# Low parts in place over the raw weight slabs, and a ring of twelve raw slots

## What was changed

`w_lo` loses its four slots and the slab's low part is written over the raw slab that it is computed from; `raw` has 12 slots instead of 8, so the memory is the same (16 slabs). A slot holds what TensorE reads until its last product, so the transfer of slab n waits for `slab_used` of slab n-12. The constants are issued behind slabs 8 and 10 as before.

```diff
-RAW = 8
+RAW = 12
+CONST_AT = 8
@@ buffers
-        raw = sb("raw", [P, RAW, SLAB])
-        w_hi, w_lo = sb("w_hi", [P, RING, SLAB], F32R), sb("w_lo", [P, RING, SLAB], F32R)
+        w_hi = sb("w_hi", [P, RING, SLAB], F32R)
+        w_lo, raw = [], []
+        for s in range(RAW):
+            at = (nc.sbuf_base + 31) // 32 * 32
+            w_lo.append(sb(f"w_lo{s}", [P, SLAB], F32R))
+            raw.append(nc.alloc_sbuf_tensor_at(f"raw{s}", [P, SLAB], F32, offset=at))
@@ sync engine
             for n in range(2, N_SLABS):
                 if n >= RAW:
-                    sp.wait_ge(lo_ready, n - RAW + 1)
-                sp.dma_start(raw[:, n % RAW, :], weights[n]).then_inc(loaded[n % RAW], 16)
-                if n == RAW:
+                    sp.wait_ge(slab_used, n - RAW + 1)
+                sp.dma_start(raw[n % RAW][:, :], weights[n]).then_inc(loaded[n % RAW], 16)
+                if n == CONST_AT:
...
-                if n == RAW + 2:
+                if n == CONST_AT + 2:
@@ scalar engine, split_to
                     if n >= RING:
                         act.wait_ge(slab_used, n - RING + 1)
-                    nc.scalar.activation(w_hi[:, n % RING, :], raw[:, n % RAW, :], ACT.Copy).then_inc(hi_ready, 1)
+                    nc.scalar.activation(w_hi[:, n % RING, :], raw[n % RAW][:, :], ACT.Copy).then_inc(hi_ready, 1)
@@ vector engine, split_to
                     dve.wait_ge(hi_ready, n + 1)
                     s = n % RING
-                    nc.vector.tensor_tensor(w_lo[:, s, :], raw[:, n % RAW, :], w_hi[:, s, :].bitcast(F32),
+                    nc.vector.tensor_tensor(w_lo[n % RAW][:, :], raw[n % RAW][:, :], w_hi[:, s, :].bitcast(F32),
                                             ALU.subtract).then_inc(lo_ready, 1)
@@ tensor engine, three_passes (and every other use of w_lo)
-                nc.tensor.matmul(out, a_hi, w_lo[:, slot, c], start=False, stop=False)
+                nc.tensor.matmul(out, a_hi, w_lo[n % RAW][:, c], start=False, stop=False)
```

More of the change, by code:

```diff
@@ L302, in load_head @@
                 c = slice(i * PIECE, (i + 1) * PIECE)
-                sp.dma_start(raw[:, 0, c], weights[0][:, c]).then_inc(head_loaded[i], 16)
+                sp.dma_start(raw[0][:, c], weights[0][:, c]).then_inc(head_loaded[i], 16)
             load_x(0)
@@ L314, in _ @@
                 c = slice(half * SLAB // 2, (half + 1) * SLAB // 2)
-                sp.dma_start(raw[:, 1, c], weights[1][:, c]).then_inc(signal, 16)
+                sp.dma_start(raw[1][:, c], weights[1][:, c]).then_inc(signal, 16)
             for n in range(2, N_SLABS):
                 if n >= RAW:
-                    sp.wait_ge(lo_ready, n - RAW + 1)
-                sp.dma_start(raw[:, n % RAW, :], weights[n]).then_inc(loaded[n % RAW], 16)
-                if n == RAW:
+                    sp.wait_ge(slab_used, n - RAW + 1)
+                sp.dma_start(raw[n % RAW][:, :], weights[n]).then_inc(loaded[n % RAW], 16)
+                if n == CONST_AT:
                     for dst, src in ((cst[:, :], consts), (pos[:, :], positions), (p_raw[:, :], pT), (gb[:, :, :, :], ln_gb),
@@ L389, in _ @@
                     c = slice(i * PIECE, (i + 1) * PIECE)
-                    nc.scalar.activation(w_hi[:, 0, c], raw[:, 0, c],
+                    nc.scalar.activation(w_hi[:, 0, c], raw[0][:, c],
                                          ACT.Copy).then_inc(head_hi if i < HEAD - 1 else hi_ready, 1)
@@ L394, in _ @@
                 c = slice(half * SLAB // 2, (half + 1) * SLAB // 2)
-                nc.scalar.activation(w_hi[:, 1, c], raw[:, 1, c], ACT.Copy).then_inc(signal, 1)
+                nc.scalar.activation(w_hi[:, 1, c], raw[1][:, c], ACT.Copy).then_inc(signal, 1)
             done[0] = 2
@@ L665, in _ @@
                         dve.wait_ge(hi_ready, 1)
-                    low(w_lo[:, 0, c], raw[:, 0, c], w_hi[:, 0, c], head_lo if i < HEAD - 1 else lo_ready)
+                    low(w_lo[0][:, c], raw[0][:, c], w_hi[:, 0, c], head_lo if i < HEAD - 1 else lo_ready)
             for half, (split, count, signal) in enumerate(((second_hi, 1, second_lo), (hi_ready, 2, lo_ready))):
@@ L669, in _ @@
                 c = slice(half * SLAB // 2, (half + 1) * SLAB // 2)
-                low(w_lo[:, 1, c], raw[:, 1, c], w_hi[:, 1, c], signal)
+                low(w_lo[1][:, c], raw[1][:, c], w_hi[:, 1, c], signal)
             done[0] = 2
@@ L1028, in _, with three_passes @@
         def _(pe):
-            def three_passes(out, a_hi, a_lo, slot, c, start, stop):
-                nc.tensor.matmul(out, a_hi, w_hi[:, slot, c], start=start, stop=False)
-                nc.tensor.matmul(out, a_hi, w_lo[:, slot, c], start=False, stop=False)
-                return nc.tensor.matmul(out, a_lo, w_hi[:, slot, c], start=False, stop=stop)
+            def three_passes(out, a_hi, a_lo, n, c, start, stop):
+                nc.tensor.matmul(out, a_hi, w_hi[:, n % RING, c], start=start, stop=False)
+                nc.tensor.matmul(out, a_hi, w_lo[n % RAW][:, c], start=False, stop=False)
+                return nc.tensor.matmul(out, a_lo, w_hi[:, n % RING, c], start=False, stop=stop)
             def x_slab(n, s, banks, g, width=HALF, refresh=None):
@@ L1049, in x_slab @@
                     last = three_passes(bank[banks[g]][0:TOK[g], 0:width], cols(x_hi, k, g), cols(x_lo, k, g),
-                                        n % RING, slice(kk * width, (kk + 1) * width), k == 0, k == DT - 1)
+                                        n, slice(kk * width, (kk + 1) * width), k == 0, k == DT - 1)
                 return last
@@ L1073, in product @@
                     k, c = 2 * d + kk, slice(kk * D + h * HALF, kk * D + (h + 1) * HALF)
-                    return three_passes(bank[banks[g][h]][0:TOK[g], :], cols(hi, k, g), cols(lo, k, g), n % RING, c,
+                    return three_passes(bank[banks[g][h]][0:TOK[g], :], cols(hi, k, g), cols(lo, k, g), n, c,
                                         start and k == 0, k == 2 * slabs - 1)
@@ L1105, in weights_low @@
                         def weights_low():
-                            return nc.tensor.matmul(out[0:OWN, :], pack_hi[:, k, :], w_lo[:, n % RING, c], start=False, stop=False)
+                            return nc.tensor.matmul(out[0:OWN, :], pack_hi[:, k, :], w_lo[n % RAW][:, c], start=False, stop=False)
                         for product in ((weights_high, weights_low) if k == 0 else (weights_low, weights_high)):
@@ L1172, in first_ffn @@
                                              x_parts[:, k, :, :].rearrange("p s t -> p (s t)"), start=(k == 0), stop=False)
-                            last = nc.tensor.matmul(bank[b][:, 0:WIN], w_lo[:, f % RING, c], x_hi[:, k, :],
+                            last = nc.tensor.matmul(bank[b][:, 0:WIN], w_lo[f % RAW][:, c], x_hi[:, k, :],
                                                     start=False, stop=(k == DT - 1))
@@ L1330, in embedding_products @@
                     for h in range(QUADS):
-                        last = three_passes(bank[(4, 5)[h]][0:MAIN, :], p_hi[:, c], p_lo[:, c], n % RING,
+                        last = three_passes(bank[(4, 5)[h]][0:MAIN, :], p_hi[:, c], p_lo[:, c], n,
                                             slice(kk * D + h * HALF, kk * D + (h + 1) * HALF), kk == 0, kk == PLE_T - 1)
```

## The computation

```python
for i in range(DEPTH):
    x = layer_norm(ALPHA * x + 0.5 * swiglu(x, gate[i, 0], up[i, 0], down[i, 0]))     # d_ff 2816
    mix = attention_and_sgu(x) @ w_out if i == 0 else short_conv_mixer(x)
    x = layer_norm(ALPHA * x + mix)
    x = layer_norm(ALPHA * x + 0.5 * swiglu(x, gate[i, 1], up[i, 1], down[i, 1]))
    x = x + (p[i] @ ple_w_proj[i]) * sigmoid(x @ ple_w_gate[i])
```

## Where the time went without the edit

| | before |
|---|---|
| times of three executions | 633.73, 634.0, 634.76 us |
| span of the profiled execution, slowest core (core 3) | 626.7 us |
| spans of all cores in it | 623.7 to 626.7 us |
| TensorE busy | 593.5 us (95%) |
| VectorE busy | 493.2 us (79%) |
| ScalarE busy | 416.0 us (66%) |
| DMA | 180.09 MB, mean 287 GB/s |
| one slab transfer | 1024 KB, median 14.7 us from issue to landing |
| one high part (ScalarE), one low part (VectorE) | 1910 ns, 2290 ns |
| SyncE, waiting for low parts before a transfer | 491.8 us, 155 times |

### One profiled run, no edit

How to read it: one execution, slowest core, us unless ns; L and a number is a source line. 1 busy time by engine, 2 the same in 40 slices (tenths; PEclk the granted TensorE clock), 3 DMA queues, 4 the chain that set the end, 5 groups by cost and what they waited for, 6 DMA issues and landing times.

```text
span 626.7 us, 7920 instructions; the slowest of 8 cores (623.7 to 626.7 us)
## 1 busy us (share of the span) xinstructions
PE 593.5 (95%) x3120; PEld 419.4 (67%) x3120; DVE 493.2 (79%) x523; ACT 416.0 (66%) x468; POOL 7.2 (1%) x14
## 2 busy tenths in 40 slices
PE   3999999999999979999999899999999899999777
PEld 2999999877668747565656455565765575556454
DVE  3578776744478878988988889888699989889785
ACT  4765665743358767777776777787676777777763
POOL 1001000000000010000000000000000000000000
PEclk9999999999999999999999999999999999999999
DMA  8999986685436536999999999999999999999960
GB/s 223 331 295 324 325 313 211 232 282 177 179 130 206 198 134 239 322 333 338 341 347 335 324 335 352 343 342 326 334 344 340 342 342 324 334 345 348 342 243 18
DMA packets 27973, 180.09 MB, mean 287 GB/s; under 512 B 4893, under 2 KB 5215, under 8 KB 6561
## 3 DMA queue, kind: packets, MB, share of 16 engines
q1 hardware_dynamic: 27937, 179.59, 84.6%
HBM read 179.31 MB, written 0.26 MB: 287 GB/s over the span
## 4 chain that ended last, share of the span: by engine, by line
PE 78%; DVE 10%; DMA 5%; ACT 4%; issue 1%; SPq 1%; DVEq 0%; ACTq 0%
PE bank L1031 20%; PE bank L1033 20%; PE bank L1032 20%; PE bank L1171 9%; DVE w_lo L649 6%; DMA raw<-weights 5%; PE bank L1173 4%; PE bank L1203 2%; ACT w_hi L375 2%; PE bank L1117 2%; PE bank L1066 1%; SPq L303 1%; PE bank L1242 0%; ACT L380 0%; DVE stats_M L760 0%
## 5 line engine op out<-in xcount | busy, mean ns | idle before, releaser
L649 DVE TENSOR_TENSOR w_lo<-raw,w_hi 128x2048 fp32r<-128x2048 f32 x167 | 378.3, 2290 | 67.9 <-ACT w_hi L375 67.7
L375 ACT ACTIVATE w_hi<-raw 128x2048 fp32r<-128x2048 f32 x167 | 314.0, 1910 | 52.8 <-PE bank L1033 34.9
L1031 PE MATMUL bank<-w_hi,x_parts 128*66 128x512 f32 (+3 forms) x392 | 153.5, 392 | 1.7 <-DVE w_lo L649 0.7
L1032 PE MATMUL bank<-w_lo,x_parts 128*66 128x512 f32 (+3 forms) x392 | 152.7, 390 | 0.0
L1033 PE MATMUL bank<-w_hi,x_parts 128*66 128x512 f32 (+3 forms) x392 | 152.7, 390 | 0.0
L1171 PE MATMUL bank<-x_parts,w_hi 128*128 128x388 f32 x352 | 106.8, 373 | 11.6 <-DVE w_lo L654 10.7
L1173 PE MATMUL bank<-x_parts,w_lo 128*128 128x194 f32 x352 | 90.7, 258 | 0.0
L1031 PE MATMUL bank<-w_hi,o_hi 128*66 128x512 f32 (+1 forms) x192 | 76.1, 396 | 3.0 <-DVE o_lo L654 2.3
L1031 PEld LDWEIGHTS bank<-w_hi,x_parts 128*66 128x66 f32 (+1 forms) x392 | 54.6, 139 | 35.8 <-DVE w_lo L649 2.6
L1033 PEld LDWEIGHTS bank<-w_hi,x_parts 128*66 128x66 f32 (+1 forms) x392 | 54.2, 138 | 34.9
L1171 PEld LDWEIGHTS bank<-x_parts,w_hi 128*128 128x128 f32 x352 | 68.1, 194 | 13.0 <-issue 9.4
(11 more groups left out here) (158 smaller groups left out, 395.6 us busy)
## 6 DMA issues: line engine op xcount, KB each, us to landing
raw<-weights SPq DMA_DIRECT2D x167, 1024.0 KB, 14.7
raw<-weights SPq DMA_DIRECT2D x4, 256.0 KB, 8.4
raw<-weights SPq DMA_DIRECT2D x2, 512.0 KB, 9.0
x<-xT SPq DMA_DIRECT2D x2, 388.0 KB, 6.2
sgu_gain<-sgu_gb SPq DMA_DIRECT2D x1, 512.0 KB
spatial_E<-sgu_wT SPq DMA_DIRECT2D x1, 264.0 KB
outT<-x SPq DMA_DIRECT2D x2, 128.0 KB, 2.0
spatial_M<-sgu_wT SPq DMA_DIRECT2D x1, 136.1 KB
```

The lines of the kernel that those rows point to most:

```text
L375: nc.scalar.activation(w_hi[:, n % RING, :], raw[:, n % RAW, :], ACT.Copy).then_inc(hi_ready, 1)
L649: nc.vector.tensor_tensor(w_lo[:, s, :], raw[:, n % RAW, :], w_hi[:, s, :].bitcast(F32), ALU.subtract).then_inc(lo_ready, 1)
L1031: nc.tensor.matmul(out, a_hi, w_hi[:, slot, c], start=start, stop=False)
L1032: nc.tensor.matmul(out, a_hi, w_lo[:, slot, c], start=False, stop=False)
```

## Measured

Change in run time: -1.3%.

The changed kernel takes 625.59 us (median of 4 executions, 624.98 to 627.15) beside 634.38 us for the kernel before (4 executions, 633.73 to 635.11). The ratio is 0.9867, 95% interval 0.9848 to 0.9885: 8.4 us faster by the ratio, 8.8 us by the medians. 629.5 us was predicted, in a range of 627.0 to 633.0; the direction was right, and the size was too small. Medians in this document are of all executions, ratios and intervals of all but the few at a lower granted clock (640 to 692 us), so a gain by the ratio and one by the medians can differ by a microsecond.

What follows compares the result with a forecast made beforehand. The prediction took the saturated weight stream to bound the kernel's end, with TensorE's 5.6 us idle time as the most to win; 634.0 us minus about 4.5 us gave 629.5 us, range 627.0 to 633.0.

Steps and rivals of the forecast that it cites:

- The weight stream sets the end: From 250 us the DMA queues are saturated at 338 GB/s, 3.1 us per slab, and this sets the end.
- The new condition is never later than the old, and wins where the low parts lag: Transfers wait only for TensorE's use of slab n-12, never longer; where low parts lag, up to four more under way.
- One to three slabs, 3 to 9 us of stream, gained when the queues saturate: Low parts' lead is near zero around 232 us, not fully recovered at saturation: one to three slabs, 3 to 9 us.
- Of the idle 5.6 us the low parts' own pace leaves a part: In the last stretch TensorE idles 5.6 of 60 us; only this can be won, less what low parts' pace keeps.
- Sum: 634.0 minus about 4.5 gives 629.5 us: Whole kernel: about 4.5 us of the 5.6 us idle time saved from 634.0 us, giving 629.5 us.
- The slower way: Mixer stage: extra transfers crowd constants and memory accesses, twenty low parts some 0.1 us longer: 636 us; chance of slower 0.05.

## Afterwards

### Why the time fell, and by more than predicted

The main cause of the outcome is the earlier release of the transfers: it lets weight slabs land while the DMA queues had idle time, in the mixer stage of layer 0 before 250 us, and these slabs are spent at the very end, in the last 16 slabs (eleven of the second feed-forward's packed down product and five of the embedding), where the stream had been the pace. With only the old release put back in the changed kernel (the transfer of slab n waits for the low part of slab n-8), everything else kept, it took 631.4 us beside 631.3 for the kernel before (ratio 1.000, interval 0.9983 to 1.0016): the whole gain is the release. Point by point:

- **The weight stream sets the end (right).** With each transfer from slab 64 on bringing only half its bytes, the kernel before took 624.1 us in place of 631.3: the stream cost it 7 to 8 us (ratio 0.987). From the use of slab 152 to the last slab's it needed 48 to 50 us, and 44.2 us without the stream's limit (medians of the 8 cores).
- **The new condition is never later than the old, and wins where the low parts lag (right).** The low part of slab n-8 implied that TensorE had used slab n-12. In the mixer stage the low parts lag: when the low part of slab 43 was written, 6 slabs beyond it had landed before the change and 10 after, more than the old limit of 8 allows, and from 180 to 220 us the queues carried 215 GB/s in place of 173 on one and the same chip.
- **One to three slabs, 3 to 9 us of stream, gained when the queues saturate (right, at and just past its upper end).** On the chip that ran both kernels under the profiler slab 64 landed 10 us earlier (286.7 to 276.4 us), a little over three slabs, and so did slab 157 (573.8 to 563.5 us): the lead is kept for 290 us. In the first pair of traces, not known to be of one chip, it was 7.5 us at slab 64 and 3.5 us at slab 157. It must be built early and kept: with the new release only from slab 64 on the gain was nil (ratio 1.000), with it only up to slab 63 it was 3 us (ratio 0.995), since the old rule then let the queues run short (share 0.96 from 250 to 400 us) and gave part of the lead back.
- **Of the idle 5.6 us the low parts' own pace leaves a part (right in kind).** TensorE idled 1.7 us from 540 to 600 us after the change. Where the changed kernel took 623.0 us, VectorE was busy 19.89 of the 20 us before 600 us: it is the pace there, with 2.29 us for a low part. In the first traced execution of the changed kernel, of 625.0 us, VectorE was busy 18.38 of 20 us with the queues full, and the last 16 slabs took 45.7 us in place of 44.2 (medians), so there the stream still cost some 1.5 us.
- **Sum: 634.0 minus about 4.5 gives 629.5 us (this is the step that failed).** The term that was mis-sized is the idle time that the stream causes, 5.6 us of which 4.5 were to be won; the change won 8.4 to 8.8 us. Two things were missed. First, the 5.6 us came from the traced execution of before, whose slowest core spanned 626.7 us; with the 1.8 us that lie between span and time in every execution that has both, that is an execution of about 628.5 us, and the saving was subtracted from a median of 634.0 us. The 7 us between span and time were in view when the sum was made. On a chip where the kernel before takes 628.8 us the change gains 5.1 us by the ratio and 5.8 us by the medians, not far from the 4.5 forecast; on one where it takes 634.6 us it gains 8.7 and 9.7 us, for the changed kernel takes 623.0 and 624.9 us there. Second, the stretch that was read ended at 600 us. On the slowest core of that trace the last 16 slabs took 50.6 us, 6.4 us more than the 44.2 us without the stream's limit, and TensorE waited another 1.4 us for a low part behind 600 us. So the stream cost some 5 to 6 us on the slowest core in executions of about 628.5 us (its last 16 slabs took 49.4 and 50.6 us), and 7 to 8 us where the kernel before took 631.3 us. Where it took 634 us only the gain of 8 to 10 us was measured.
- **The slower way (did not happen).** Low parts took 2289 ns each, against 2290 before, with more transfers in flight.

What stays open is where an execution of 634 us of the kernel before loses its additional 6 us; none was traced. The nearest trace is of the changed kernel with the old release put back: 632.3 us, slowest core 630.5 us. It is 3.8 us longer than the slowest core of the first trace of the kernel before. Of these, comparing the slowest cores, 1.5 us had been lost when slab 64 was used (303.2 against 301.7 us), another 1.0 us when slab 152 was used (573.9 against 571.4 us), and 1.3 us fell in the last 16 slabs (51.9 against 50.6 us). So a longer execution does not lose its time in the last slabs alone. The stream's pace may be a part of it: between the landings of slabs 64 and 157 a slab took the changed kernel 3.128 us on the chip of 634.6 us and 3.091 us on that of 628.8 us (medians of 8 cores), and 0.037 us over the 104 slabs from 64 to the last are 3.8 us, close to the 3.9 us by which the two gains differ by the medians. This was worked out from one trace on each chip, not isolated.

### What to carry to other kernels

A ring's release can be moved from "the intermediate part is written" to "the last reader is done" at no cost in memory, if the part is written over its source; it pays where the intermediate part is written late, close ahead of its reader, while the queues have idle time, and the slabs gained are worth something only if a later stage is starved by the stream. A deeper ring inside a stretch that is already saturated was worth nothing by itself here (ratio 1.000), but it was needed to keep the lead that had been built before it (with the old release in that stretch 3 us were left). And before idle time of a trace is subtracted from a measured time, put the traced execution's slowest span beside that time: a gap of more than the usual offset (1.8 us here, against the 7 us found) says that the trace shows another case than the one that is timed.

### What the runs showed of the hardware

The same kernel took 629.0, 631.3, 634.6 and 628.8 us on four chips, with granted clocks of 0.99 to 1.00 on every core in the executions near these medians. The kernel whose stream had a reserve varied less, 624.9 and 623.0 us on two chips where the kernel before took 634.6 and 628.8. A time and a trace of one kernel can therefore differ by 1% if they come from different chips; which part of the chip makes the difference is not shown.

With eight cores streaming at once, a core's saturated queues (share 1.00) sustained 332 to 340 GB/s from 250 to 400 us, on different chips and kernels (these are the two ends), and 344 GB/s from 540 to 600 us in the first trace of the kernel before:

```profile
250.00:400.00 150.00, 147.04 (x690) 88.39 (x689) 130.85 (x109) 110.27 (x101) 0.00 (x0) 1.00 1.00 332
```

```profile
250.00:400.00 150.00, 147.08 (x690) 88.38 (x688) 130.85 (x110) 110.26 (x101) 0.00 (x0) 1.00 1.00 340
```

The first is the changed kernel, core 3, on the chip where before took 634.6 us, the second the changed kernel, core 2, where it took 628.8 us. The Trainium skill (HBM Reference, Specifications (TRN2)) gives an effective figure of about 358 GB/s per core when both cores of a pair stream; the rates measured over these 150 us lie 5 to 7% below it. A subtraction of 128 x 2048 elements that VectorE writes over one of its own sources takes as long as one into another buffer, 2289 against 2290 ns.
